# First gather of a routed mixture of experts: one round's rows, masks stationary, against two rounds' rows at once

### Which function is being tuned?

```
hn = rmsnorm(h, norm_ffn_g)                       # 512 x 1024
glog = hn @ w_rg + b_rg                           # 4 groups, the best one is taken
elog = (hn @ w_re + b_re) of the chosen group     # 8 experts in a group, the best 2 are taken
tw = softmax(top 2 of elog) * softmax(glog)[chosen group]
for e in range(32):                               # w_gate, w_up: 1024 x 512, w_down: 512 x 1024
    y += combine[:, e] * ((silu(hn @ w_gate[e]) * (hn @ w_up[e])) @ w_down[e])
out = rmsnorm(h + y, norm_final_g)
```

### Which lines change?

The first gather makes the rows of round 0 alone. The mask is the stationary operand (128 columns), and half of a token row (512 columns) the moving one; the result, with a packed row on each partition, is copied to packT, transposed in blocks of 128x128 on TensorE, and copied to packT again, the left half by ScalarE and the right half by ScalarE or VectorE. The rows of round 1 are made in the same way inside round 0: between the up and the down product, with the last transposes behind the down product. There they take the place of the two filling matmuls. The low parts of tokens 2 and 3 are made in halves, one of them before the one-hots; the one-hots of the first gather are 128 columns wide, and a mask for round 1 is made from the weights. The transposes of round 0's row weights move from before its up product to behind it. The comparison buffers of the sorting move in SBUF.

```diff
             sp.dma_start(R[7][:, :], flat(w_gate, 3)).then_inc(slot_loaded[3], 16)
             sp.wait_ge(logits_done, TT)
             sp.dma_start(R[6][:, :], flat(w_gate, 2)).then_inc(slot_loaded[3], 16)
-            sp.wait_ge(hn_lo_ready, TT)
+            sp.wait_ge(last_low, 4)
...
+            def rows_part(r, part, t, n, last=False):
+                mm = pe.matmul(bank[2 + n][:, :], onehot[:, t, r * P:(r + 1) * P],
+                               part[:, t, 4 * n:4 * n + 4, :].rearrange("p c q -> p (c q)"),
+                               start=(part is hn_hi and t == 0), stop=last)
+                if last:
+                    mm.then_inc(main.pack_done, 1)
+
             def gather_first():
 
-                def add_part(part, t, c):
-                    last = part is hn_lo and t == TT - 1
-                    mm = pe.matmul(bank[PACK_BANKS[c // 2]][:, (c % 2) * 2 * P:(c % 2 + 1) * 2 * P],
-                                   part[:, t, c, :], onehot[:, t, :], start=(part is hn_hi and t == 0 and c % 2 == 0),
-                                   stop=last, skip_group_check=True)
-                    if last and c % 2 == 1:
-                        mm.then_inc(main.pack_done, 1)
-
...
-                def add_high(t):
+                def add_both(part, t):
+                    for n in range(2):
+                        rows_part(0, part, t, n)
+
+                pe.wait_ge(first_onehot, 1)
+                pe.wait_ge(hn_hi_ready, 1)
+                add_both(hn_hi, 0)
+                pe.wait_ge(hn_lo_ready, 1)
+                add_both(hn_lo, 0)
+                for t in range(1, TT):
                     pe.wait_ge(first_onehot, t + 1)
                     pe.wait_ge(hn_hi_ready, t + 1)
-                    for c in range(KT):
-                        add_part(hn_hi, t, c)
-
-                def add_low(t):
-                    pe.wait_ge(hn_lo_ready, t + 1)
-                    for c in range(KT):
-                        add_part(hn_lo, t, c)
-
-                add_high(0)
-                add_low(0)
-                for t in range(1, TT):
-                    add_high(t)
-                add_low(1)
-                pe.wait_ge(hn_lo_ready, TT)
-                for c in range(KT):
-                    for t in (2, 3):
-                        add_part(hn_lo, t, c)
+                    add_both(hn_hi, t)
+                pe.wait_ge(hn_lo_ready, 2)
+                add_both(hn_lo, 1)
+                for n in range(2):
+                    pe.wait_ge(last_low, 2 * n + 1)
+                    rows_part(0, hn_lo, 2, n)
+                    pe.wait_ge(last_low, 2 * n + 2)
+                    rows_part(0, hn_lo, 3, n, last=True)
+
+            def gather_second(n):
+                for part in (hn_hi, hn_lo):
+                    for t in range(TT):
+                        rows_part(1, part, t, n, last=(part is hn_lo and t == TT - 1))
+
+            def turn_gathered(r, n):
+
+                pe.wait_ge((rows_left, rows_right)[n], r + 1)
+                for c in range(4 * n, 4 * n + 4):
+                    mm = pe.transpose(bank[2 + n][:, c % 4 * P:(c % 4 + 1) * P], packT[:, c, r * P:(r + 1) * P], ident[:, :])
+                mm.then_inc((left_turned, right_turned)[n], 1)
...
-            def project(line, slots, odd, dst, done, packed=None, half_done=None, part_of=None):
...
                         pe.wait_ge(line.pack_b if c // 2 % 2 else line.pack_a, packed + c // 4)
+                    if gathered == 0 and c == 1:
+                        turn_gathered(0, 1)
+                    if gathered is not None and c % 4 == 0:
+                        pe.wait_ge(line.pack_b if c else line.pack_a, gathered + 1)
                     for s in range(n_e):
                         mm = pe.matmul(dst[s * w:(s + 1) * w, :], packT[:, c, odd * P + s * w:odd * P + (s + 1) * w],
...
 
             keep_warm(1)
             gather_first()
+            turn_gathered(0, 0)
             for i in range(LAST):
                 odd = i % 2
...
                 elif i >= 2:
                     pe.wait_ge(main.h_added, 8 * (i - 1))
-                project(main, slots_of(i, 0), odd, bank[0], main.gate_done, packed=None if odd else i + 1,
-                        half_done=gate_half_done if i < 3 else None, part_of=None if i else first_gate_part)
+                project(main, slots_of(i, 0), odd, bank[0], main.gate_done, packed=None if odd or i == 0 else i + 1,
+                        half_done=gate_half_done if i < 3 else None, part_of=None if i else first_gate_part,
+                        gathered=i if i < 2 else None)
+                if i:
+                    turn_weights(main, odd)
+                project(main, slots_of(i, 1), odd, bank[1], main.up_done, half_done=None if i else up_half_done)
                 if i == 0:
                     pe.wait_ge(first_weights, 1)
-                turn_weights(main, odd)
-                project(main, slots_of(i, 1), odd, bank[1], main.up_done, half_done=None if i else up_half_done)
-                if i not in (0, OVER_AT):
+                    turn_weights(main, odd)
+                    pe.wait_ge(second_onehot, 1)
+                    gather_second(0)
+                elif i == OVER_AT:
+                    fill(512)
+                else:
                     spread(main, i - 1, 0, 1 - odd)
+                turn_rows(main, i)
+                if i == 0:
+                    gather_second(1)
+                    turn_gathered(1, 0)
+                elif i == OVER_AT:
+                    fill(256)
                 else:
-                    fill(512)
-                turn_rows(main, i)
-                if i in (0, OVER_AT):
-                    fill(256)
-                if i not in (0, OVER_AT):
                     pe.wait_ge(main.onehotT_ready, i + 1)
                     spread(main, i - 1, 1, 1 - odd)
                 if i == 0:
                     pe.wait_ge(ranks_read, 1)
                 project_down(main, slots_of(i, 2), i, 8 * (i - 1) + 3 if i else None, None if i else down_half_done)
+                if i == 0:
+                    turn_gathered(1, 1)
...
 
+            def copy_rows(r, n):
+                act.wait_ge(main.pack_done, 2 * r + n + 1)
+                act.activation(packT[:, 4 * n:4 * n + 4, r * P:(r + 1) * P],
+                               bank[2 + n][:, :].rearrange("q (c p) -> q c p", c=4),
+                               ACT.Copy).then_inc((rows_left, rows_right)[n], 1)
+
+            def copy_turned(r, n):
+                act.wait_ge((left_turned, right_turned)[n], r + 1)
+                act.activation(packT[:, 4 * n:4 * n + 4, r * P:(r + 1) * P],
+                               bank[2 + n][:, :].rearrange("p (c q) -> p c q", c=4),
+                               ACT.Copy).then_inc((main.pack_a, main.pack_b)[n], 1)
+
+            def first_pair():
+                act.wait_ge(main.gate_done, 1)
+                act.activation(silu_g[:, :], bank[0][:, :], ACT.Silu).then_inc(main.silu_ready, 1)
+                copy_rows(1, 0)
+                copy_actT(main, 0)
+                copy_rows(1, 1)
+                copy_turned(1, 0)
+                act.wait_ge(main.row_weight_ready, 1)
+                for n in range(2):
+                    high_y(main, 0, 0, n)
+                copy_turned(1, 1)
+
...
             act.wait_ge(h_ready, 8)
-            copy_pack(main, 0)
-            for i in range(LAST):
+            copy_rows(0, 0)
+            copy_turned(0, 0)
+            first_pair()
+            for i in range(1, LAST):
...
             norm_h(1)
 
-            def low_h(t):
+            def low_h(t, part, made):
                 dve.wait_ge(hn_hi_ready, t + 1)
-                dve.scalar_tensor_tensor(out=hn_lo[:, t, :, :], in0=hg[:, t, :, :], scalar=rstd[:, t:t + 1],
-                                         in1=hn_hi[:, t, :, :].bitcast(F32), op0=ALU.mult,
-                                         op1=ALU.subtract).then_inc(hn_lo_ready, 1)
-
...
                 then(dve.tensor_reduce(rows_of[:, :, t0:t1], cand[:, :, t0:t1, :], AX.X, ALU.add))
 
+            low_h(2, left, last_low)
             dve.wait_ge(choices_spread, 2)
...
             def first_rows(t):
-                dve.tensor_scalar(onehot[:, t, :], spaced_iota[:, :], row_first[:, t:t + 1], None,
+                dve.tensor_scalar(onehot[:, t, 0:P], spaced_iota[:, 0:P], row_first[:, t:t + 1], None,
                                   ALU.is_equal).then_inc(main.row_step, 1)
 
             def second_rows(t):
                 dve.wait_ge(main.row_step, t + 1)
-                dve.scalar_tensor_tensor(out=onehot[:, t, :], in0=spaced_iota[:, :], scalar=row_second[:, t:t + 1],
-                                         in1=onehot[:, t, :].bitcast(F32), op0=ALU.is_equal,
+                dve.scalar_tensor_tensor(out=onehot[:, t, 0:P], in0=spaced_iota[:, 0:P], scalar=row_second[:, t:t + 1],
+                                         in1=onehot[:, t, 0:P].bitcast(F32), op0=ALU.is_equal,
```

(47 more changed lines are left out.)

### What does the profiler show before the change?

The page is one execution under the profiler, slowest core; times in us unless marked ns, Lnnn a source line. Parts: engine busy times, 40 slices in busy tenths (PEclk is TensorE's granted clock), DMA queues, the critical chain, the costliest instruction groups (busy, mean ns, idle before and its releaser), DMA issues.

```text
span 909.2 us, 11370 instructions
## 1 busy us (share of the span) xinstructions
PE 856.2 (94%) x4647; PEld 553.8 (61%) x4647; DVE 426.3 (47%) x811; ACT 213.9 (24%) x393; POOL 3.7 (0%) x17
## 2 busy tenths in 40 slices
PE   8999999999999999999999965999996799999986
PEld 7888888777777888888734522353642353644532
DVE  5538325677674344436787122324333314435123
ACT  6422222464444222223201100101100001100114
POOL 0000000000000100000000000000000000000000
PEclk9999999999999999999999977999998899999999
DMA  8554312122222743692589999999999999999995
GB/s 295 133 99 113 103 47 93 47 93 66 74 94 63 221 118 93 267 400 78 200 319 427 405 430 426 426 425 425 427 421 426 427 426 428 430 427 428 427 411 203
DMA packets 68263, 246.86 MB, mean 272 GB/s; under 512 B 22472, under 2 KB 46064, under 8 KB 54640
## 3 DMA queue, kind: packets, MB, share of 16 engines
q1 hardware_dynamic: 68128, 246.07, 69.4%
q10 hardware_dynamic: 80, 0.02, 0.0%
HBM read 243.98 MB, written 2.10 MB: 271 GB/s over the span
## 4 chain that ended last, share of the span: by engine, by line
PE 84%; DMA 8%; DVE 4%; issue 2%; ACT 1%; SPq 0%; DVEq 0%; POOL 0%; POOLq 0%; ACTq 0%
PE bank L869 18%; PE bank L921 9%; PE bank L574 9%; PE bank L576 9%; PE bank L575 9%; DMA R<-w_down 5%; DMA R<-w_up 3%; PE bank L853 2%; PE by_side L853 2%; PE bank L603 2%; PE bank L601 2%; PE bank L602 2%; PE bank L949 2%; PE bank L950 1%; PE by_side L551 1%
## 5 line engine op out<-in xcount | busy, mean ns | idle before, releaser
L869 PE MATMUL bank<-R,packT 128*64 128x512 f32 (+1 forms) x1004 | 186.9, 608 | 17.8 <-issue 7.9
L869 PEld LDWEIGHTS bank<-R,packT 128*64 128x64 f32 (+1 forms) x1004 | 58.5, 129 | 128.0 <-issue 127.3
L574 PE MATMUL bank<-xnT_hi,whi 128*128 128x512 f32 x288 | 113.6, 395 | 1.7 <-DVE wlo L1356 1.7
L1356 DVE TENSOR_TENSOR wlo<-raw,whi 128x2048 fp32r<-128x2048 f32 x33 | 75.5, 2287 | 84.8 <-ACT whi L1083 84.7
L576 PE MATMUL bank<-xnT_hi,wlo 128*128 128x512 f32 x288 | 112.2, 389 | 0.0
L575 PE MATMUL bank<-xnT_lo,whi 128*128 128x512 f32 x288 | 112.1, 389 | 0.0
L921 PE MATMUL bank<-R,actT 128*64 128x512 f32 (+1 forms) x416 | 82.3, 641 | 15.3 <-DMA R<-w_down 15.0
L1083 ACT ACTIVATE whi<-raw 128x2048 fp32r<-128x2048 f32 x33 | 63.0, 1908 | 66.3 <-PE by_side L576 33.8
L921 PEld LDWEIGHTS bank<-R,actT 128*64 128x64 f32 (+1 forms) x416 | 24.9, 136 | 67.0 <-issue 66.3
L1838 DVE SCALAR_TENSOR_TENSOR y_lo<-bank,small,y_hi 128x512 fp32r<-128x512 f32 x26 | 19.4, 750 | 93.4 <-ACT y_hi L1262 93.4
L574 PEld LDWEIGHTS bank<-xnT_hi,whi 128*128 128x128 f32 x288 | 54.1, 188 | 13.2 <-issue 2.5
(11 more groups left out here) (370 smaller groups left out, 1305.0 us busy)
## 6 DMA issues: line engine op xcount, KB each, us to landing
R<-w_up SPq DMA_DIRECT2D x30, 2048.0 KB, 16.7
R<-w_gate SPq DMA_DIRECT2D x26, 2048.0 KB, 20.7
R<-w_down SPq DMA_DIRECT2D x23, 2048.0 KB, 19.3
raw<-w_in SPq DMA_DIRECT2D x17, 1024.0 KB, 5.1
R<-w_down SPq DMA_DIRECT2D x12, 1024.0 KB, 9.3
R<-w_gate SPq DMA_DIRECT2D x8, 1024.0 KB, 10.9
raw<-w_in SPq DMA_DIRECT2D x20, 256.0 KB, 4.6
raw<-w_branch_a SPq DMA_DIRECT2D x4, 1024.0 KB, 5.2
```

Source lines behind the costliest of these rows:

```text
L574: pe.matmul(dst, hi_w, hi_x, start=start, stop=False)
L869: mm = pe.matmul(dst[s * w:(s + 1) * w, :], packT[:, c, odd * P + s * w:odd * P + (s + 1) * w], part_of(s, c) if part_of else R[2 * slots[ ...
L1356: dve.tensor_tensor(wlo[c % 2][:, :], raw[c % 2][:, :], whi[c % 2][:, :].bitcast(F32), ALU.subtract).then_inc(lo_split, 1)
```

### How fast was the old version?

| what | before |
|---|---|
| time, median of 3 runs | 912.4 us |
| the profiled execution: own time, span | 910.9 us, 909.2 us |
| TensorE busy, share of the span | 856.2 us, 94% |
| VectorE, ScalarE busy | 426.3 us, 213.9 us |
| HBM traffic over the span | 271 GB/s |
| DMA rate from 550 to 700 us and from 700 to 880 us | 425 GB/s, 427 GB/s |
| first gather on TensorE, from and to | 445.5 us to 453.4 us |
| gate, up, down products of round 0 begin | 453.4 us, 461.1 us, 470.7 us |
| gate product of round 1 begins | 477.8 us |

### Did it help?

About level: a run takes 0.31% more time than it did.

| what | before | after |
|---|---|---|
| time, median of 19 runs each | 911.9 us | 914.2 us |
| ratio of after to before, with its 95% interval | | 1.0031 [1.0025, 1.0037] |
| the profiled execution: own time, span | 910.9 us, 909.2 us | 915.6 us, 913.9 us |
| TensorE busy | 856.2 us | 858.1 us |
| gate product of round 0 begins | 453.4 us | 451.5 us |

The kernel became slower by 2.8 us by the ratio (0.0031 of 911.9; interval 2.3 to 3.4); the medians alone lie 2.3 us apart. The two profiled executions lie 4.7 us apart: the one of before is 1 us under its median, the one of after 1.4 us over its own. So the readings go by positions on TensorE first. They rest on one execution of each kernel; the first gather begins at 445.53 us before and at 445.33 us after.

What follows compares the result with a forecast made beforehand. TensorE was taken to bound round 0 by releasing weight loads, its delay reaching the end through round 2's half-gate release. Terms -2.5, +3.4 and +0.5 us gave about 1.4 us lost: 913.7 us, between 911.0 and 915.5.

Steps and rivals of the forecast that it cites:

- What bounds the stage: Half-way release of round 2's gate product, 515.1 us: TensorE has no idle time from 480 us, so round 0's delay arrives whole.
- The gate product of round 0 begins 2.4 us earlier: Round 0's start: a shorter one-round gather moves the gate product from 453.5 to near 451.1 us; up ends at 465.6.
- The forecast's terms as given: First gather: 16 passes 3.7 us, one-hot waits about 0.4, then copy, four transposes, copy with hand-overs about 2 us.
- The right half's transposes: Inside round 0's gate product: these transposes of the gathered rows were to add 0.44 us.
- From up to down about 6.0 us instead of 2.6: Round 0: weight transposes, sixteen passes, row_weights, act_rows and eight transposes fill about 6.0 us; four more transposes (0.5) follow down.
- The sum, 1.4 us later in round 1: Start of round 1: -2.5 us at up's end, +3.4 between up and down, +0.5 behind down; about 1.4 us lost.
- The earlier first loads only lengthen the idle time before the release: Round 0's first loads come earlier, but their bytes gain nothing before the release at 515.1 us.
- the way to the other side: Earlier loads count, queued bytes cover the late release, stream starts 2 us earlier: 910.4 us; faster by over 0.2% had 0.18.

### Why the forecast of a small loss held, and which terms were off

The main cause: the rows of round 1 are made inside round 0, at a place where TensorE's progress releases the weight loads and where the load queue has only a few microseconds in reserve (about 4 us before, about 2 us in the changed kernel, at the release half way through round 0's down product). With the new form of the first gather alone, the kernel took 1.4 us less than before (ratio 0.9985, 0.9972 to 0.9997). With the second gather in round 0 it took 2.8 us more (1.0031, 1.0025 to 1.0037). So the second part costs 4.2 us (about 3 to 5.5), and the first gives 1.4 us (0.3 to 2.5). TensorE's total work hardly changed (858.1 us busy against 856.2); what counts is where it lies.

How near the forecast came is in part luck. The point, 913.7 us, lies 0.5 us from the measured 914.2, but it started from 912.4 us, where the median of before is now 911.9, and the change itself, 2.8 us, is twice the 1.4 us forecast. Of the three outcomes, a time within 0.2% of before was held the likeliest (0.47); slower by over 0.2%, which came (0.31%), had 0.35.

Point by point:

- *What bounds the stage: the loads run at full rate from about 520 us, and the end inherits the last release at which loads run short, half way through round 2's gate product.* This held in the main. That release moved from 515.1 to 517.2 us; the changed kernel still had 362 GB/s from 520 to 525 us, and behind 545 us both kernels stream at 425 to 426 GB/s. With 3.0 us of idle work put into round 0 of the kernel before, the release came 3.0 us later and the time rose by 2.5 us (1.3 to 3.7). With the same four matmuls put behind that release (3.7 us there), the time did not change (0.9995, 0.9985 to 1.0004), although TensorE is 94% busy over the span: there they only shortened a wait for weights, from 8.4 to 5.5 us. But the lateness is not handed on unchanged: what the end follows is the landing of round 2's w_down. In the profiled execution of the changed kernel the down product that waits for it began 4.7 us later than before, where the release was 2.1 us late, and the execution ended 4.7 us later; with the idle work in round 0 it began 2.55 us later, where the release was 3.0 us late. The Trainium skill, "Perfetto Trace Analysis", section "Optimization Strategy", says that a kernel can have several regimes with the most-contended engine changing between them, and that the gaps on that engine are to be traced to what blocks it. The two runs with idle work agree: up to that release TensorE sets the loads (2.5 us for 3.0 us), behind it the loads set TensorE (no change).
- *The gate product of round 0 begins 2.4 us earlier, near 451.1 us.* It began at 451.5 us, 1.9 us earlier. From the first copy of the left half (449.44) to the gate product are 2.1 us, as assumed. The forecast's terms as given, one after the other (445.5, 3.7, 0.4 and 2 us), make 451.6, not 451.1; 451.1 comes out only if that copy starts near 449.1 us, beside the right half's last passes, which the forecast does not say. It did start beside them, but 0.3 us later. The right half's transposes took 0.59 us inside the gate product, not 0.44. So the up product ended at 466.2 us, not 465.6.
- *From up to down about 6.0 us instead of 2.6, then 0.5 us behind down.* It was 5.9 and 0.6 us. Half a microsecond of this is the wait for row_weights on VectorE: with the weight transposes put back ahead of the up product, the down product began 0.4 us earlier as counted from the gather (the time, 2.1 us over before with an interval of 0.8 to 3.4, does not resolve this).
- *The sum, 1.4 us later in round 1, hence 1.3 to 1.4 us of time.* Round 1 began 1.9 us later and the release came 2.1 us later; the time rose by 2.8 us (2.3 to 3.4). The mechanism was right and the size too small: 0.5 us come from the terms above and 0.2 us from round 1. The rest, 0.7 us (0.2 to 1.3 by the interval), is not settled; in the profiled execution 0.4 us more arise until the last load of round 2's w_down is issued (2.55 us later than before), and 2.1 us more until it lands, the latter in this one execution. What the sum left out: the loads fell below full rate not only at the last release but behind three earlier ones (372, 359 and 328 GB/s in the five microseconds from 475, 485 and 505 us, where before had 416 to 433).
- *The earlier first loads only lengthen the idle time before the release.* They counted for a while, but not at the end: by 475 us the changed kernel had received 0.64 MB more, 1.5 us of full rate. By 525 us it had lost 1.9 MB, or 4.5 us, most of it behind the late releases. The net, 2.95 us, is near the measured 2.8 us, but these two executions end 4.7 us apart, so the agreement proves little. So the way to the other side, an early stream with the late release covered, failed at its second half: moving the first loads early used up queued bytes, and at 476 us the reserve was about 2 us in place of 4.

The 4.7 us between the two profiled ends are more than the runs bear out; these executions differ from their kernels' medians by 1.0 and 1.4 us.

### What carries over to other kernels?

Where a stream of loads is released by the consumer's progress, find the last release at which the loads run short: compute ahead of it costs the end most of its length, and compute behind it is free as long as a later wait for data is longer. Work moved from ahead of a first product into the gap behind it is no gain while that gap, too, lies ahead of the release. To test such a reading, put the same idle work once ahead and once behind: here 3.0 us ahead cost 2.5 us (1.3 to 3.7), and 3.7 us behind cost nothing (-1.4 to 0.4), with a wait of 8.4 us to cover them. Then follow the lateness from the release to the landing of the loads: it can grow or shrink on the way (2.1 us became 4.7 us in one execution, 3.0 us became 2.55 us in another).

### What did the runs show of the hardware?

The busy share of the DMA engines does not show a falling rate. In the changed kernel's windows from 475 to 490 us the DMA engines are counted busy for a share of 0.98 to 1.01 while only 359 to 375 GB/s arrive, where the kernel before moved 416 to 426 GB/s in the same windows at a share of 1.00 to 1.02. So the rate, and not the busy share, tells of the loss. By issue and landing the queue was not empty there either: the first loads issued at 475.9 and 483.5 us landed after 7.2 and 7.7 us, where one into an empty queue (at 449.5 us) took 5.1 us. Why the packets take longer then was not tried.

TensorE's granted clock at the first gather differs from one execution to the next. Five idle matmuls ahead of it took 6.2 us in the profiles before and after (granted clock 0.58 from 437 to 441 us), and the gather then ran at 1.00. With four idle matmuls added in round 0, behind all this, the kernel before runs the same instructions up to here, and they took 4.5 us. In the kernel with the first gather alone they took 4.5 us (clock 1.00), TensorE was idle for 0.98 us behind them and for 0.55 us just ahead of the gather, and the gather ran at 0.53 from 445.5 to 449 us, near 1.2 GHz in place of 2.4. With the weight transposes put back they also took 4.5 us, with idle times of 0.97 and 0.56 us at the same places, and the gather ran at 1.00. The low clock cost 1.0 us in that execution (the first copy came 5.15 us after the start of the gather, not 4.11); that it is one source of the spread between runs (912.8 to 916.5 us after the change) is not shown.
